# Rows 1 and 3 of the first tile requested by ScalarE's queue, weights behind one wait, first group in token halves, tile 1's squares later

### What is the reference?

```python
def even_layer(h, w_in, conv_w, pool_w, pool_scale, w_out):
    proj = h @ w_in                      # 1024 -> 3072
    xa, gb, gc, za, xp, zp = jnp.split(proj, np.cumsum([A_WIDTH] * 4 + [B_WIDTH]).tolist(), axis=-1)
    ya = short_gated_conv(xa, gb, gc, conv_w) * jax.nn.silu(za)
    yb = multiscale_pool(xp, pool_w, pool_scale) * jax.nn.silu(zp)
    return jnp.concatenate([ya, yb], axis=-1) @ w_out

def odd_layer(h, w_in, ln_g, ln_b, w_s, b_s, w_out):
    u, v, z = jnp.split(h @ w_in, 3, axis=-1)
    v = layernorm(v, ln_g, ln_b)         # then mixed within chunks of 128 tokens by tril(w_s)
    ...
    return (u * sv * jax.nn.silu(z)) @ w_out

def reference(...):
    for i in range(2):
        h = rmsnorm(x, pre_norm[i])
        m = even_layer(h, ...) if i == 0 else odd_layer(h, ...)
        x = x + rmsnorm(m, post_norm[i])
```

### What does the change do?

Rows 1 and 3 of tile 0 are requested by ScalarE at its start; SyncE requests rows 0 and 2. `cst2` is split: its identity comes behind row 0, the rest behind tile 1's rows. The constants `cst` come after row 0 and the identity. The first two weight requests are issued one after the other behind the wait for row 1, and several later ones no longer stand behind arithmetic in GpSimd's order; `Wout0` is requested right after the last `w0`. Tile 1's rows wait for `w0` 6 and 9 (before: 4 and 7). `gpo` is loaded by layers: the first half waits for the second piece of `Wout0`, the second half comes in tile 3. The first group A of tile 0 is computed in token halves: tokens 0 to 255 of its first two products before the transpose of row 3, of its other two after it, then tokens 256 to 511 of all four; the dummy products before row 3's transpose and before the group go. Squares, sums and scalings of tiles 1 and 2 stand later in `ORDER`. Left out of the diff below: declarations of semaphores, the waits for the four pieces of `Wout0` one by one, and a wait of the mask for the rest of `cst2`.

```diff
@@ -36,10 +36,11 @@
     st = [("ldp", 0, 0), ("ldp", 0, 1), ("ldp", 0, 2), ("ldp", 0, 3), ("ldp", -1, 0),
-          ("sq", 0, 0), ("var", 0, 0), ("w0", 0, 0), ("sq", 0, 1), ("var", 0, 1), ("pre", 0, 0), ("sq", 0, 2), ("var", 0, 2),
-          ("pre", 0, 1), ("tr", 0, 0), ("w0", 0, 1), ("sq", 0, 3), ("var", 0, 3), ("tr", 0, 1), ("pre", 0, 2),
+          ("sq", 0, 0), ("var", 0, 0), ("w0", 0, 0), ("w0", 0, 1), ("sq", 0, 1), ("var", 0, 1), ("pre", 0, 0), ("sq", 0, 2), ("var", 0, 2),
+          ("pre", 0, 1), ("tr", 0, 0), ("sq", 0, 3), ("var", 0, 3), ("tr", 0, 1), ("pre", 0, 2),
           ("pre", 0, 3), ("tr", 0, 2), ("tr", 0, 3), ("wx", 0, 0), ("plw", 0, 0), ("w0", 0, 3),
-          ("sq", -1, 0), ("var", -1, 0), ("pre", -1, 0), ("w0", 0, 4), ("w0", 0, 2), ("wx", 0, 1), ("w0", 0, 6), ("w0", 0, 7)]
+          ("sq", -1, 0), ("var", -1, 0), ("pre", -1, 0), ("w0", 0, 4), ("w0", 0, 2), ("wx", 0, 1), ("w0", 0, 6), ("w0", 0, 7),
+          ("w0", 0, 5), ("wx", 0, 2), ("w0", 0, 9), ("w0", 0, 10)]
     for k in range(NB):
         p, n = k - 1, k + 1
         last = n == NB
@@ -70,15 +71,25 @@
         if k == 0:
-            st += [("A", 0, 0), ("tr", -1, 0), ("fold", 0, 0), ("ldp", 1, 0), ("ldp", 1, 1), ("w0", 0, 5), ("wx", 0, 2)]
-            st += [("A", 0, 1), ("A", -1, 0), ("A", -1, 1), ("conv", 0, 0), ("conv", 0, 1), ("w0", 0, 9), ("w0", 0, 10)]
+            st += [("A", 0, 0), ("tr", -1, 0), ("fold", 0, 0), ("ldp", 1, 0), ("ldp", 1, 1)]
+            st += [("A", 0, 1), ("A", -1, 0), ("A", -1, 1), ("conv", 0, 0), ("conv", 0, 1)]
+            st += [("w0", 0, 8), ("wx", 0, 3), ("w0", 0, 11)] + [("wout0", 0, q) for q in range(4)]
             st += [("B", -1, 0), ("B", 0, 0), ("ldp", 1, 2), ("ldp", 1, 3), ("fold", 0, 1)]
-            st += [("sq", 1, 0), ("var", 1, 0), ("sq", 1, 1), ("var", 1, 1), ("w0", 0, 8), ("wx", 0, 3), ("w0", 0, 11)]
-            st += [("A", 0, 2), ("A", -1, 2), ("pre", 1, 0), ("pre", 1, 1), ("conv", 0, 2), ("B", -1, 1), ("B", 0, 1)]
-            st += [("fold", 0, 2), ("sq", 1, 2), ("var", 1, 2), ("sq", 1, 3), ("var", 1, 3), ("wout0", 0, 0)]
-            st += [("A", 0, 3), ("A", -1, 3), ("pre", 1, 2), ("pre", 1, 3), ("tr", 1, 0), ("tr", 1, 1), ("B", -1, 2), ("fold", 0, 3)]
-            st += [("tr", 1, 2), ("tr", 1, 3), ("conv", 0, 3)]
-            st += [("B", 0, 2), ("B", -1, 3), ("B", 0, 3)]
+            st += [("A", 0, 2), ("A", -1, 2), ("sq", 1, 0), ("var", 1, 0), ("conv", 0, 2), ("B", -1, 1), ("B", 0, 1)]
+            st += [("sq", 1, 1), ("var", 1, 1), ("fold", 0, 2), ("pre", 1, 0), ("pre", 1, 1)]
+            st += [("A", 0, 3), ("A", -1, 3), ("sq", 1, 2), ("var", 1, 2), ("tr", 1, 0), ("tr", 1, 1), ("B", -1, 2), ("fold", 0, 3)]
+            st += [("sq", 1, 3), ("var", 1, 3), ("pre", 1, 2), ("conv", 0, 3), ("B", 0, 2), ("pre", 1, 3), ("tr", 1, 2)]
+            st += [("tr", 1, 3), ("B", -1, 3), ("B", 0, 3)]
+        elif k == 1:
+
+            st += head
+            st += [("A", k, 0), ("B", k, 0), ("out", p, 0), ("pvar", p, 0), ("conv", k, 0), ("pst", p, 0)] + mid1
+            st += [("A", k, 1)] + nxt(("sq", 0), ("sq", 1)) + [("conv", k, 1), ("out", p, 1), ("pvar", p, 1)]
+            st += [("pst", p, 1)] + mid2 + [("B", k, 1)] + nxt(("ssum", 0), ("var", 0), ("sq", 2))
+            st += [("A", k, 2)] + nxt(("sq", 3), ("pre", 0), ("pre", 1)) + [("out", p, 2), ("pvar", p, 2), ("conv", k, 2)]
+            st += [("pst", p, 2)] + mid3 + nxt(("tr", 0)) + [("B", k, 2)] + nxt(("ssum", 1), ("var", 1), ("tr", 1))
+            st += [("A", k, 3)] + nxt(("pre", 2), ("pre", 3), ("tr", 2), ("tr", 3), ("gm", 0))
+            st += [("out", p, 3), ("pvar", p, 3), ("conv", k, 3), ("pst", p, 3), ("B", k, 3)]
         elif layer_of(k) == 0:
             st += head
             st += [("A", k, 0)] + nxt(("sq", 0), ("sq", 1))
...
@@ -336,14 +349,19 @@
                     ti = max(k, 0) % NT
                     rows = HAL if k < 0 else 128
                     src = xh_d if k < 0 else (x_d if layer_of(k) == 0 else x1_d)[ti * T + u * 128:ti * T + u * 128 + 128, :]
+                    if k == 0 and kind == "ldp" and u % 2 == 1:
+
+                        if u == 1:
+                            e.dma_start(out=cst[:, :], in_=cst_d[:, :]).then_inc(s_cst, 16)
+                        continue
                     ring_free(s)
                     if layer_of(k) == 1:
                         e.wait_ge(*stored["st", k - NT, u])
                     if s == ("ldp", 1, 0):
-                        e.wait_ge(s_w0[4], 16)
+                        e.wait_ge(s_w0[6], 16)
                     if s == ("ldp", 1, 2):
-                        e.wait_ge(s_w0[7], 16)
+                        e.wait_ge(s_w0[9], 16)
                     if parts_of(s) == 1:
                         e.dma_start(out=row(kind, k, u)[0:rows, :], in_=src).then_inc(loaded(kind, k, u)[0], 16)
                     else:
@@ -353,12 +371,13 @@
                                         in_=src[:, 256 * a:256 * a + 256].rearrange("(g j) e -> j g e", j=32)
                                         ).then_inc(loaded(kind, k, u)[0], 16)
                     if s == ("ldp", 0, 0):
-                        e.dma_start(out=cst[:, :], in_=cst_d[:, :]).then_inc(s_cst, 16)
-                    if s == ("ldp", 0, 1):
-                        e.dma_start(out=cst2[:, :], in_=cst2_d[:, :]).then_inc(s_id, 16)
+                        e.dma_start(out=cst2[:, 0:128], in_=cst2_d[:, 0:128]).then_inc(s_id, 16)
                     if s == ("ldp", 1, 3):
-                        e.wait_ge(s_w0[11], 16)
-                        e.dma_start(out=gpo[:, :, :], in_=gpo_d.rearrange("p (l d) -> p l d", l=2)).then_inc(s_gpo, 16)
+                        e.dma_start(out=cst2[:, 128:384], in_=cst2_d[:, 128:384]).then_inc(s_blk, 16)
+                        e.wait_ge(s_wo0[1], 16)
+                        e.dma_start(out=gpo[:, 0, :], in_=gpo_d[:, 0:D]).then_inc(s_gpo[0], 16)
+                    if s == ("ldp", 3, 3):
+                        e.dma_start(out=gpo[:, 1, :], in_=gpo_d[:, D:2 * D]).then_inc(s_gpo[1], 16)
                     if s == ("ldp", 2, 3):
                         e.dma_start(out=wm, in_=wst_d[:, :]).then_inc(s_wst, 16)
                         e.dma_start(out=cterm[:, :, :], in_=bsb_d.rearrange("p (h t) -> p h t", h=8)).then_inc(s_bsb, 16)
@@ -430,6 +449,15 @@
                     i = e.matmul(out=dst, lhsT=Win[:, slot, dk, :], rhs=rhs[:, dk, :], start=(dk == 0), stop=(dk == 7))
                 return i
+            def first_half(pair):
+
+                e.wait_ge(d_hT, nHT["tr", 0, 1])
+                e.wait_ge(s_w0[pair], 16)
+                for i in (2 * pair, 2 * pair + 1):
+                    part = parts["A"][i]
+                    bank_free(("A", 0, 0), part)
+                    chunk(i, bank(("A", 0, 0), part)[:, 0:256], hT[0][:, :, 0:256])
+
             def rows_ready(k, dk):
                 if k >= NPE:
@@ -449,7 +477,9 @@
                 kind, k, j = s
                 if kind == "tr" and k < NPE:
                     if k == 0:
-                        warm((14, 4, 4, 4)[j])
+                        warm((14, 4, 4, 0)[j])
+                    if k == 0 and j == 3:
+                        first_half(0)
                     if k == 0 and j == 0:
                         e.wait_ge(s_ident, 1)
                     rows = HAL if k < 0 else 128
@@ -463,6 +493,8 @@
                         i = e.transpose(out=dst[:, dk * 128:dk * 128 + rows], in_=xi[0:rows, dk * 128:(dk + 1) * 128],
                                         identity=identb[0:rows, 0:rows])
                     i.then_inc(p_tr, 1)
+                    if k == 0 and j == 3:
+                        first_half(1)
                 elif kind in ("A", "B") and k < 0:
                     e.wait_ge(d_hT, nHT["tr", -1, 0])
                     if kind == "A":
@@ -476,7 +508,10 @@
                         chunk(6 * j + 4, bank(s, "xp")[:, 0:HAL], hTh).then_inc(p_ch, 1)
                 elif kind in ("A", "B"):
                     if s == ("A", 0, 0):
-                        warm(3)
+                        for i, part in enumerate(parts["A"]):
+                            chunk(i, bank(s, part)[:, 256:512], hT[0][:, :, 256:512],
+                                  0 if i == 0 else None).then_inc(p_ch, 1)
+                        continue
                     for i, part in enumerate(parts[kind]):
                         if k == 0 and i % 2 == 0:
                             e.wait_ge(s_w0[3 * j + (2 if kind == "B" else i // 2)], 16)
@@ -484,6 +519,8 @@
                         chunk(6 * j + (4 if kind == "B" else 0) + i, bank(s, part), hT[par(k)],
                               k if s == ("A", k, 0) and i == 0 else None).then_inc(p_ch, 1)
                 elif kind == "ssum":
+                    if k == NPE and j == 0:
+                        e.wait_ge(s_blk, 16)
                     e.wait_ge(a_sq, nSq["sq", k, 2 * j + 1])
                     bank_free(s, "q")
```

(35 more changed lines are left out.)

### What does the profiler show before the change?

How to read it: one execution, slowest core, us unless ns; L and a number is a source line. 1 busy time by engine, 2 the same in 40 slices (tenths; PEclk the granted TensorE clock), 3 DMA queues, 4 the chain that set the end, 5 groups by cost and what they waited for, 6 DMA issues and landing times.

```text
span 951.4 us, 15962 instructions; the slowest of 8 cores (945.1 to 951.4 us)
## 1 busy us (share of the span) xinstructions
PE 923.7 (97%) x4551; PEld 434.8 (46%) x4641; DVE 590.1 (62%) x993; ACT 426.6 (45%) x1103; POOL 432.2 (45%) x375
## 2 busy tenths in 40 slices
PE   7997999999999999999999999999999999999997
PEld 3443444444444444444444444444444444444443
DVE  3573786986878688687845655455554635555435
ACT  4353436346353544635346353543545455352312
POOL 5440544455344444535537355443635436255342
PEclk8998999999999999999999999999999999999999
DMA  9999233456424342442997634243352333431142
GB/s 175 178 174 228 91 131 108 155 100 197 121 71 132 112 155 67 141 123 74 201 213 152 162 134 117 72 145 89 113 133 71 129 111 100 123 133 45 47 153 111
DMA packets 61734, 121.05 MB, mean 127 GB/s; under 512 B 6592, under 2 KB 35520, under 8 KB 61520
## 3 DMA queue, kind: packets, MB, share of 16 engines
q1 hardware_dynamic: 52736, 103.10, 35.0%
q0 software_dynamic: 8912, 16.91, 12.2%
HBM read 103.34 MB, written 33.55 MB: 144 GB/s over the span
## 4 chain that ended last, share of the span: by engine, by line
PE 88%; DMA 4%; DVE 2%; issue 2%; SPq 1%; POOL 1%; ACT 1%; DVEq 0%; POOLq 0%; ACTq 0%
PE psG L430 52%; PE psO L552 21%; PE psG L512 12%; DMA ring<-x 3%; PE psG L525 2%; DMA Win<-win 1%; PE psG L552 1%; SPq L352 1%; DVE tmpw L761 1%; POOL small L917 0%; PE psG L489 0%; SPq L348 0%; ACT xs L588 0%; DVE hT L695 0%; DVE tmpc L744 0%
## 5 line engine op out<-in xcount | busy, mean ns | idle before, releaser
L430 PE MATMUL psG<-hT,Win 128*128 128x512 bf16 x2502 | 564.1, 379 | 6.9 <-DMA Win<-win 3.5
L430 PEld LDWEIGHTS psG<-hT,Win 128*128 128x128 bf16 x2560 | 247.6, 98 | 290.4 <-issue 6.0
L953 POOL TENSOR_TENSOR ring<-ring,tmpo 128x1024 f32<-128x1024 f32 x60 | 147.9, 2465 | 84.1 <-DVE tmpo L882 84.1
L552 PE MATMUL psO<-Wout,yT 128*128 128x512 bf16 x502 | 117.8, 385 | 7.3 <-DMA Wout<-wout 4.7
L663 ACT ACTIVATE tmpo<-psO 128x1024 f32<-128x1024 f32 x60 | 61.3, 1022 | 131.9 <-PE psO L552 131.8
L512 PE MATMUL psG<-Wv,hT 128*128 128x512 bf16 x502 | 112.3, 379 | 0.7 <-DVE tmpa L814 0.2
L947 POOL TENSOR_TENSOR small<-small 128x1 f32<-128x1 f32 x64 | 42.5, 665 | 141.0 <-DVE small L858 138.1
L552 PE MATMUL psO<-Win,yT 128*128 128x512 bf16 x454 | 104.2, 379 | 0.5
L588 ACT ACTIVATE xs<-ring,small 128x256 bf16<-128x256 f32 x224 | 93.5, 497 | 23.5 <-POOL small L917 23.5
L636 ACT ACTIVATE vbuf<-psG,small 128x512 bf16<-128x512 f32 x64 | 46.3, 774 | 119.2 <-DVE small L799 119.2
L942 POOL TENSOR_TENSOR yT<-tmpa,tmps 128x512 bf16<-128x512 f32 x64 | 80.8, 1272 | 33.0 <-DVE tmps L805 32.5
(11 more groups left out here) (87 smaller groups left out, 787.6 us busy)
## 6 DMA issues: line engine op xcount, KB each, us to landing
ring<-x SPq DMA_DIRECT2D x72, 512.0 KB, 5.8
ring<-x SPq DMA_DIRECT2D x224, 128.0 KB, 3.8
x<-ring SPq DMA_DIRECT2D x32, 512.0 KB, 3.1
out<-ring SPq DMA_DIRECT2D x31, 512.0 KB, 2.9
Win<-win POOLq DMA_DIRECT2D x8, 512.0 KB, 11.4
Win<-winz POOLq DMA_DIRECT2D x8, 512.0 KB, 14.1
Wout<-wout POOLq DMA_DIRECT2D x4, 512.0 KB, 17.9
Wv<-winv POOLq DMA_DIRECT2D x4, 512.0 KB, 15.4
```

The costliest lines, as they stand in the source:

```text
L430: i = e.matmul(out=dst, lhsT=Win[:, slot, dk, :], rhs=rhs[:, dk, :], start=(dk == 0), stop=(dk == 7))
L552: i = e.matmul(out=pso(k, j)[:, eh * 512:(eh + 1) * 512], lhsT=yT[par(k)][:, ck, j * 128:(j + 1) * 128], rhs=Wout[l][:, ck, eh * 512:(eh + ...
L953: e.tensor_tensor(out=x_in[:, :], in0=x_in[:, :], in1=tmpo[n % 2][:, :], op=ALU.add).then_inc(g_add, 1)
```

### How long did it take before?

| | |
|---|---|
| time, median of 3 runs | 953.03 us (951.55 to 970.74) |
| profiled execution | 952.95 us, span of its slowest core 951.4 us |
| spans of the 8 cores | 945.1 to 951.4 us |
| PE busy | 923.7 us (97%) |
| DVE, ACT, POOL busy | 590.1, 426.6, 432.2 us |
| chain that ended last | PE 88%, DMA 4%, DVE 2%, issue 2% |
| layer 0 weights: `Win` 8 requests | 512 KB each, 11.4 us to landing |
| `Wout` 4 requests | 512 KB each, 17.9 us to landing |

### What was predicted before the run?

TensorE was taken as busy nearly without a gap after about 120 us, so gains are early idle time plus clock: 2.5 + 2.5 + 4.7 + 2.8 - 1.5 = 11 us, 953 to 942 us, 8 in 10 between 936 and 950.

### What happened to the run time?

Faster: a run takes 0.75% less time than it did.

The changed kernel takes 945.41 us (median of 4 runs, 943.46 to 946.02) against 952.62 us before: the ratio is 0.9925, 95% interval 0.9903 to 0.9946, some 7.2 us faster. The forecast was 942 us, range 936 to 950. One of the four executions of the kernel before, 970.74 us, fell in a slower state of the chip, and all ratios leave such executions out.

What follows compares the result with a forecast made beforehand.

Steps and rivals of the forecast that it cites:

- the wait for tmpo: TensorE's 1.9 us wait for tmpo, the scaled output projection, was expected to stay, with no gain counted.
- later squares: Squares of tiles 1 and 2, placed later, may cost 1.5 us where TensorE waits for a transpose.
- Output weights: TensorE's 4.7 us wait for Wout: all gained by earlier requests, without gpo's 1 MB and tile 2's rows beside them.
- 2.8 us of clock: TensorE's granted clock, 0.93 over 46 us, loses 3.2 us; 2.8 us expected back once idling before the projection goes.
- Start: Tile 0's first group A: half its products move into dummy-product time, against competing weight requests; 2.5 us gained.
- Weights of tile 0: TensorE's 3.5 us wait for Win: weights come earlier, but TensorE also asks earlier; 2.5 us gained.

### Why was the prediction right in its time and wrong in its terms?

**The main cause of the measured 7.2 us** is the order of tile 1's stage. Before, ScalarE came to the squares of tile 2 while their rows were still being loaded, and stood there, in its longest wait, 4.3 us on one core, 9.9 us on the slowest and between the two on the other six. Behind the squares stood a copy out of PSUM whose data was ready, and behind the copy, over VectorE and GpSimd, `tmpo`, the scaled copy of the first output projection without which TensorE can't start the second one. The same squares held up a small sum product in TensorE's own order, by 0.4 to 1.8 us on seven cores. From the first projection to the second it took 15.30 us in the mean of the cores, and 10.36 us after the change. With the old order of that stage put back alone, the kernel took 952.71 us, 0.9983 of the 954.75 us that the kernel before took beside it, and the distance was 15.1 us again; with the new order alone in the kernel before, it took 951.08 us, 0.9955, which is 4.3 us gained. The Trainium skill says in PSUM — Partial Sum Buffer, section Engine vs sequencer instructions, that the queues of ScalarE, VectorE and GpSimd are "strict FIFO"; the trace agrees: the copy ran at 88.01 us, right behind squares that had begun at 84.37 us, after a 4.26 us wait for their rows.

**The step that failed most: the wait for tmpo, 1.9 us, was to stay, and later squares were to cost 1.5 us.** I booked the reordering of squares as a loss and took the wait for tmpo as a fixed one. It was 3.1 us on six cores, it was the end of the chain above, and it went. The loss exists but is smaller: with the new order TensorE waits for tile 2 once more, 0.2 us, and the next projection comes 0.69 us later than it did (17.96 against 17.27 us behind the fourth), on every core. The waits of TensorE named VectorE; the releaser's own releasers, followed back, lead to ScalarE's 9.9 us for a row, which stood in the table of ScalarE's waits on the same core.

**Output weights, 4.7 us and 2.8 us of clock: the mechanism right, the size taken from one core.** Three of eight cores waited for Wout (1.6, 2.7, 4.7 us); five lost nothing to it, and one of them was within 0.9 us of the slowest (950.5 against 951.4 us), so removing that wait alone could not give 7.5 us. The early request did matter, but mostly together with the order: all other parts of the change without the order gained 1.6 us (0.9983), the order alone left 0.8 to 5.2 us of waiting for Wout on seven cores, and with the early request (and gpo by layers) added to it the ratio went from 0.9955 to 0.9920, 3.3 us. I also put part of it down to the bytes of gpo. With gpo's 1 MB back beside Wout0 and the request still early, Wout0 took 5.0 us longer to land, but the ratio was 0.9919, so by difference it was the request time. Requests that stand behind tile 1's squares go out when those are done; with Wout0 and gpo both put back in the changed kernel, whose squares are later, they went out at 64.8 us behind a stretch with idle DMA engines, and the kernel took 956.92 us, 1.0022 of before. So the later squares of tile 1 need the early request: the two parts of the change don't add up independently. The clock did come back: 0.93 of the 2.4 GHz level in the mean of 74 to 120 us on the slowest core before, where idle stretches lay in it, and 1.00 after. But not by the weights alone, as I had booked it: four cores that never waited for Wout before were at 0.96 too, and with all but the new order in place, where none waited for Wout and all for tmpo, five of eight were still at 0.96.

**Start, 2.5 us: nothing.** The halves do start earlier, at 17.09 us against 19.45 us on the slowest cores, but the group ends where it did: the work behind it begins at 25.89 us in the mean before and at 25.66 us after, and the changed kernel with the old start took 946.38 us, 0.9915, against 0.9925. The rows did not come sooner by a second queue. On core 0 the first square starts at 5.59 us before and 8.27 us after, the fourth at 12.35 and 13.94 us; in the mean of the cores the first starts at 5.23 and 7.73 us, and with the old start put back at 5.41 us. In the Trainium skill, DMA: Bandwidth & Descriptors, section Issuing engines are not separate DMA queues, requests from several engines run on the same 16 DMA engines and save only the issue time; the trace agrees, and shows besides that the row needed first is then the one that loses. The prediction had no term for that.

**Weights of tile 0, 2.5 us: gained, and given back.** Tile 1's first transpose comes 3.73 us earlier in the mean (61.58 to 57.85 us). At the first projection 1.25 us is left (83.57 to 82.32 us), and 1.1 us of that is the waits for Wout that went, so the earlier weights leave nothing: from that transpose to the point where TensorE wants Wout it took 20.87 us before and 24.48 us after. TensorE then waits for tile 1's rows, 1.7 to 3.5 us (0.4 or 0.5 us before), which were requested later and squared later, and on the slowest core the clock fell to 0.88 in the mean of 45 to 74 us. A kernel without these parts, the kernel before with only the new order and the early Wout0, took 947.32 us, 0.9920: within the noise of the full change. Together the paced rows, the w0 requests ahead of their arithmetic, the late squares of tile 1, the halves and the second queue add nothing that can be measured.

So the sum of 11 us was above the measured 7.2 us, and that the forecast of 942 us was near 945.41 us was luck: a term that I took as fixed (order and tmpo, 4.3 us alone and 5.5 us when taken out) stood in for two that weren't there. What stays open: which of the paced rows, the early w0 requests and the late squares of tile 1 gives and how much; they were tried only together. The late squares take something: on three cores ScalarE waited only 0.4 to 0.6 us for tile 1's rows, and TensorE still waited 1.7 to 1.9 us for the scaled rows. Nor was it separated, within the new order, what the squares gave and what the sum product that moved with them.

### What carries over to other kernels?

Where TensorE waits for another engine, follow the chain back to the first thing that is not computed: an engine that works in order and stands at an input not yet loaded holds up finished work behind it, and the name of the waiting engine says nothing of it. Put work on data still in flight behind what can already run, but not so far that its own consumer waits: the new order around tile 2's squares gave 4.3 us, while tile 1's squares, moved back as well, were part of why TensorE waited up to 3.5 us for tile 1. Put requests ahead of arithmetic that may wait, so that the DMA engines never run dry. Before a wait is booked as a gain, look whether all cores have it: the slowest core's page shows one way of being late, and the others may be as late for another reason.

### What did the runs show of the hardware?

Requesting rows 1 and 3 from a second queue delayed row 0: with rows 0, 1 and 3 requested within the first 2 us, the first square began at 8.27 us instead of 5.59 us on core 0 (8.02 instead of 5.03 us on core 3), and the first two rows came so close together that the second square needed no wait, where it had waited 1.14 us.

The bytes of one transfer delayed another: with 1 MB of `gpo` moved beside the four requests for `Wout0`, 512 KB each, they took 29.1 us to land instead of 24.1 us (medians, mean of the cores).

Neighbouring cores didn't share the delay evenly. With `Wout0` and `gpo` both late, in each of the nine executions that count one core of every pair (0 and 1, 2 and 3, 4 and 5, 6 and 7) ended 3.0 to 10.1 us behind the other; in the changed kernel the distance was 0 to 4.0 us. In the profiled one the slower four took 19.5 to 20.5 us in the median to land their `Wout0`, the others 14.7 to 16.5 us. What the two cores of a pair share isn't shown.
